# A new order of the engines' calls in the mixer's steps of a transformer layer with sliding attention and mLSTM

## The chip, the cores and the metric

The kernel runs on all 8 cores of one Trainium2 chip. Core c works on batch row c // 2 and on half c % 2 of its 8192 tokens, without exchange between cores. The metric is the device time of the slowest core in microseconds. It was 2180.59 us before the change (median of 3 runs, 2179.59 to 2180.7).

## The reference, cut to what matters

```
h = rmsnorm(x); proj = h @ w_in           # q, k, v | mq, mk, mv, mo, mi, mf | gates
attn = sliding_window_attention(rope(aq), rope(ak), av, sinks)      # window 128
mq, mk = silu(causal_depthwise_conv([mq, mk]))                      # width 4
cell = mlstm_chunkwise(mq, mk, mv, mi, mf)    # chunks of 128, a state carried from chunk to chunk
mlstm = sigmoid(mo) * head_rmsnorm(cell)
merged = sigmoid(g_a) * (attn @ w_ab) + sigmoid(g_m) * (mlstm @ w_mb)
x = x + rmsnorm(merged @ w_out)
x = x + rmsnorm((silu(h2 @ w_gate) * (h2 @ w_up)) @ w_ffn_out)      # h2 = rmsnorm(x)
```

## The kernel before, in words

There are two programs one behind the other: the mixer (everything up to `merged @ w_out`) and the FFN. The change touches only the mixer.

The mixer works on tiles of 256 tokens, two chunks of 128 each, in a software pipeline of steps `s`. Chunk numbers are `2 * t` and `2 * t + 1`.

The **first half** (steps -2 to 15) runs over the tokens that lie ahead of a core's own half. It only carries the mLSTM state: for tile t = s + 2 it turns the normalised tokens (`turn_h`), projects the gate inputs (`proj_kvg`) and the keys before the convolution (`proj_mqk(t, 2)` and `(t, 3)`), and sums the log gates (`cumsum`, `turn_ab`); for tile s it projects the values (`proj_tok("MV", ...)`) and adds to the state (`turn_mk`, `state_in`). Between the two lies a chain of small operations: `running_max` on DVE, `decay` on ACT, `to_spread` on DVE, `spread` on PE, `log_w` on DVE, `exp_w` on ACT, `weigh_v` on POOL. In this half POOL also casts the later weights (`cast`), one or two pieces a step. Step 14 is the first that prepares a tile of the core's own (`main`).

The **second half** (steps 16 to 33) does for tile s the attention (`scores`, `row_max` on DVE, `diagonal` on POOL, `scores_T`, `attend` on ACT, `band` on POOL, `values`, `norm` on DVE) and the cell (`cell_s`, `causal`, `cell_num`, `square_n`, `cell_floor`, `cell_scale` on POOL, `cell_out`), for tile s + 1 the projections and the convolution (`conv`, `tanh_c`, `silu`), for tile s - 1 the eight column blocks of gates and branches (`gates(v, ob)`, `branches(v, ob)`, `tanh_x`, `merge`, `merge_add`) and for tile s - 2 the last projection (`proj_out`). Step 16 has no gates, branches or output; in it POOL casts the last eight weight pieces, four before `cell_scale(32)` and four before `cell_scale(33)`.

What sets the order: each engine has its own list of calls for a step, written out by hand (`pe_mix`, `act_mix`, `dve_mix`, `pool_mix`), and runs it strictly in that order. The engines meet only at semaphores. PE's results lie in 8 banks of PSUM. Banks 6 and 7 are kept for `cell_num` and `proj_out`; every other call of PE takes the next of a ring of 6 (`take`), and waits until the engine that reads the bank has freed it. So each take waits for the reader of the result that was taken six takes before, and a new order on PE also gives every result another predecessor in its bank.

Two more facts on the code. ACT's table loads are placed by the compiler: in the first half there are two a step, one ahead of the `Ln` in `log_f` (L867) and one ahead of the first `tanh_c` (L858). And `fs[t % 2]`, which `log_w(t)` writes, is read by `state` of tile t - 2.

## Time and profile before

| | us |
|---|---|
| median of the runs shown | 2180.59 |
| the profiled execution | 2180.26 |
| its span (core 5, the slowest) | 2178.7 |
| other cores' spans | 2171.5 to 2178.0 |
| mixer, up to the first FFN matmul | 0 to 1242.6 |
| steady steps of the first half (spread to spread) | 13.5 to 15.6 |
| step 16 (spread to spread) | 55.5 |
| steady steps of the second half | 56.4 to 57.7 |

How to read it: a step is measured here from one `spread` matmul (L396) on PE to the next, since this is issued once a step. PE busy is the time in which at least one matmul runs; matmuls overlap, so a stretch that is all busy can still be slow, when the granted clock (PEclk, 1.00 is 2.4 GHz, 0.50 is 1.2 GHz) is low. Over the whole span PE is busy for 92%, DVE 46%, POOL 44%, ACT 38%.

### The profile page before, as it was taken

Reading aid. Unit: us, or ns where it says so; the run is one execution under the profiler, and the core shown is the slowest. Engines: PE = TensorE matmul, PEld = TensorE weight load, DVE = VectorE, ACT = ScalarE, POOL = GpSimd, SP = SyncE. Lnnn points to the kernel's source line nnn. Section 1 sums busy time; section 2 is a strip of 40 time slices with the busy share of each in tenths; the row PEclk is TensorE's granted clock in tenths of the full one; section 3 lists DMA queues with packets and bytes.
Section 4 is the critical chain, followed back from the end, with each engine's and each line's share of the span. In section 5 each row is a group of like instructions: output and inputs, shape, how many; then the busy total and the mean of one; then the engine's idle time right before and its main releaser. Section 6 shows DMA issues by size and latency. Waiting matters only on the chain. (4 is left out here: it accounts for less than half of the span.)

```text
span 2178.7 us, 44444 instructions; the slowest of 8 cores (2171.5 to 2178.7 us)
## 1 busy us (share of the span) xinstructions
PE 2008.0 (92%) x13473; PEld 1145.8 (53%) x13473; DVE 994.7 (46%) x2487; ACT 834.0 (38%) x1906; POOL 958.2 (44%) x1342
## 2 busy tenths in 40 slices
PE   2777767999999999999998799999999999999998
PEld 1444434666666666666665444444444444444443
DVE  4777755666666666666664121212222222212121
ACT  3677644455545444554444121222222222212111
POOL 2777687676666666766666202111110202020202
PEclk9888979999999999999999899999999999999999
DMA  7454332433333433331211491212020203030201
GB/s 204 154 156 156 107 123 59 81 81 76 81 80 86 90 90 91 81 90 50 71 60 50 155 283 56 68 39 78 20 97 11 97 11 106 10 104 13 78 1 58
DMA packets 102005, 185.22 MB, mean 85 GB/s; under 512 B 8720, under 2 KB 59280, under 8 KB 101648
## 3 DMA queue, kind: packets, MB, share of 16 engines
q1 hardware_dynamic: 75904, 165.08, 23.5%
q0 software_dynamic: 25872, 17.30, 6.4%
q8 instruction: 117, 1.92, 0.4%
q14 instruction: 112, 0.92, 0.2%
HBM read 166.11 MB, written 50.86 MB: 100 GB/s over the span
## 5 line engine op out<-in xcount | busy, mean ns | idle before, releaser
L330 PE MATMUL PS<-hT,arena 128*128 128x256 bf16 (+1 forms) x2816 | 351.3, 277 | 0.7 <-DVE arena L1054 0.5
L1942 DVE TENSOR_TENSOR f_actT<-f_sg,PS 128x512 bf16<-128x512 bf16 x176 | 120.9, 687 | 454.5 <-PE PS L1836 423.9
L330 PE MATMUL PS<-arena,hT 128*128 128x512 bf16 (+2 forms) x1536 | 311.2, 345 | 12.3 <-DVE cacc L1156 4.5
L1836 PE MATMUL PS<-hT,arena 128*128 128x512 bf16 x1408 | 310.0, 380 | 9.1 <-PEq L1673 9.1
L1836 PE MATMUL PS<-f_h2T,arena 128*128 128x512 bf16 x1408 | 306.5, 379 | 0.0
L1878 PE MATMUL PS<-arena,f_actT 128*128 128x512 bf16 x1408 | 305.2, 379 | 0.0
L330 PEld LDWEIGHTS PS<-hT,arena 128*128 128x128 bf16 x2816 | 275.1, 99 | 53.4 <-issue 4.9
L1906 ACT ACTIVATE f_sg<-PS 128x512 bf16<-128x512 f32 x176 | 104.3, 596 | 366.7 <-PE PS L1836 366.6
L1836 PEld LDWEIGHTS PS<-hT,arena 128*128 128x128 bf16 x1408 | 134.8, 96 | 176.7 <-issue 13.5
L1878 PEld LDWEIGHTS PS<-arena,f_actT 128*128 128x128 bf16 x1408 | 137.7, 98 | 166.2
L1836 PEld LDWEIGHTS PS<-f_h2T,arena 128*128 128x128 bf16 x1408 | 137.3, 98 | 163.3
L330 PEld LDWEIGHTS PS<-arena,hT 128*128 128x128 bf16 x1536 | 137.2, 103 | 132.8 <-issue 45.1
L1805 POOL TENSOR_SCALAR f_hst<-f_hst 128x1 f32<-128x1 f32 x28 | 5.3, 190 | 395.4 <-ACT f_h L1889 395.4
L851 ACT ACTIVATE arena<-PS 128x512 bf16<-128x512 f32 x128 | 76.2, 595 | 261.0 <-PE PS L330 259.4
L1953 DVE SCALAR_TENSOR_TENSOR f_r<-PS,f_yst,f_gains 128x512 f32<-128x512 f32 x64 | 45.1, 746 | 283.3 <-POOL f_yst L1813 283.3
L1811 POOL TENSOR_TENSOR f_yst<-f_yst 128x1 f32<-128x1 f32 x32 | 6.2, 193 | 359.1 <-ACT f_h L1921 359.1
L1156 DVE SCALAR_TENSOR_TENSOR cacc<-PS,convw_s,cacc 128x256 f32<-128x256 f32 x288 | 139.3, 484 | 32.2 <-DVE cacc L1156 1.4
L1921 ACT ACTIVATE f_h<-PS 128x512 bf16<-128x512 f32 x64 | 38.2, 597 | 275.3 <-PE PS L1878 275.3
L330 PE MATMUL PS<-arena 128*128 128x256 bf16 x1024 | 132.7, 273 | 0.0
L330 PE MATMUL PS<-arena,mergedT 128*128 128x512 bf16 x512 | 119.0, 386 | 10.8 <-DVE rsq L1269 7.5
L1255 DVE SCALAR_TENSOR_TENSOR prb<-arena,PS 128x512 f32<-128x512 bf16 x128 | 87.8, 686 | 79.6 <-ACT arena L851 37.4
L1540 POOL TENSOR_TENSOR mergedT<-prb 128x256 bf16<-128x256 f32 x128 | 92.2, 725 | 69.3 <-DVE prb L1255 69.1
(165 smaller groups left out, 2948.6 us busy)
## 6 DMA issues: line engine op xcount, KB each, us to landing
arena<-w_bf SPq DMA_DIRECT2D x33, 512.0 KB, 8.8
xb<-xp SPq DMA_DIRECT2D x32, 512.0 KB, 3.9
xb<-xm SPq DMA_DIRECT2D x32, 512.0 KB, 4.8
xr<-xm SPq DMA_DIRECT2D x32, 512.0 KB, 5.2
out<-xr SPq DMA_DIRECT2D x32, 512.0 KB, 3.7
f_xr<-out SPq DMA_DIRECT2D x32, 512.0 KB, 3.9
out<-f_xr SPq DMA_DIRECT2D x32, 512.0 KB, 2.7
f_xh<-out SPq DMA_DIRECT2D x28, 512.0 KB, 4.7
```

Source lines behind the costliest of these rows:

```text
L330: ins = e.matmul(out_ap, lhsT=l, rhs=r, start=(i == 0), stop=(i == n - 1))
L851: e.activation(out=tg[i % 2][:], in_=P[:, 0:2 * T1], func=AF.Tanh, scale=0.5).then_inc(f, 1)
L1156: ins = STT(out=y, in0=P[:, 1 + j:1 + j + T1], scalar=convw[:, m, j:j + 1], in1=y, op0=ALU.mult, op1=ALU.add)
L1255: STT(out=pr[i % 2], in0=tg[i % 2][:], scalar=1.0, in1=P[:, :], op0=ALU.add, op1=ALU.mult).then_inc(f, 1)
L1540: TT(out=mergedT[:, ob, :], in0=pr[i % 2][:, 0:T1], in1=pr[i % 2][:, T1:2 * T1], op=ALU.add).then_inc(mg_done, 1)
L1811: after(e.tensor_tensor(out=s[:, 2:3], in0=s[:, 0:1], in1=s[:, 1:2], op=ALU.add))
L1836: ins = e.matmul(RING[u % NR], lhsT=l, rhs=r, start=(i == 0), stop=(i == n - 1))
L1878: ins = e.matmul(RING[u % NR], lhsT=actT[:, jb, c * 128:(c + 1) * 128], rhs=Wfo[:, jb, nh * 512:(nh + 1) * 512], start=(jb == 0), stop=(jb ...
L1906: e.activation(out=sg[jb % 2][:], in_=RING[u % NR], func=AF.Silu).then_inc(rfree[u % NR], 1)
L1921: e.activation(out=h2[:, nh * 512:(nh + 1) * 512], in_=RING[u % NR], func=AF.Square, accum_out=yst[:, g % 8, nh:nh + 1]).then_inc(yssq, 1)
L1942: e.tensor_tensor(out=actT[:, jb, :], in0=sg[jb % 2][:], in1=RING[u % NR], op=ALU.mult).then_inc(rfree[u % NR], 1)
L1953: e.scalar_tensor_tensor(out=r2[nh], in0=RING[u % NR], scalar=yst[:, g % 8, 3:4], in1=gains2[:, 1, nh * 512:(nh + 1) * 512], op0=ALU.mult, ...
```

## The change

Nothing that is computed changes, and no instruction is added or dropped. The lists of calls of PE, ACT, DVE and POOL are put in another order in both halves. One wait is added in `log_w(t)`: from t = 2 on it waits until `state(2 * t - 3)` has freed its bank. SP's list (the loads and stores) is the same.

The core of the diff, first half, with the new order of each engine written out for a steady step (before, then after):

```
PE   before: turn_h, turn_mk, turn_h, state_in(2s-1), kvg, turn_mk, kvg, mqk 2, spread, MV, mqk 3, MV, state_in(2s), cumsum, turn_ab
PE   after:  turn_h, turn_mk, turn_h, kvg, state_in(2s-1), kvg, turn_mk, mqk 2, spread, mqk 3, MV, MV, cumsum, state_in(2s), turn_ab
ACT  before: evict_h x2, evict_kt x2, decay, square_x, log_f, evict_mv, square_x, tanh_c 2, evict_mv, tanh_c 3, exp_w
ACT  after:  square_x, evict_h x2, evict_kt, decay, evict_kt, log_f, exp_w, evict_mv, square_x, evict_mv, tanh_c 2, tanh_c 3
DVE  before: kvg, state(2s-1), to_spread, kvg, conv 2, log_w, head, conv 3, alpha, head, silu 2, state(2s), silu 3, running_max
DVE  after:  to_spread, kvg, kvg, state(2s-1), log_w, conv 2, conv 3, alpha, head, silu 2, head, state(2s), silu 3, running_max
POOL before: rstd_x, cast, weigh_v, rstd_x, keep, weigh_v, cast
POOL after:  keep, rstd_x, cast, weigh_v, rstd_x, weigh_v, cast
```

The core of the diff, second half:

```diff
 # PE
+                    if b:
+                        proj_tok("MV", 2 * t, C_MV)
+                        scores(2 * t)
                     if u < NT + 2:
                         turn_h(2 * u)
-                    if b:
-                        proj_tok("MV", 2 * t, C_MV)
-                        scores(2 * t)
                     if o:
                         proj_out(2 * w)
...
+                    if a:
+                        proj_kvg(2 * u + 1)
                     if o:
                         proj_out(2 * w + 1)
-                    if a:
-                        proj_kvg(2 * u + 1)
-                    if b:
+                    if b:
+                        proj_tok("MO", 2 * t, C_MO)
                         values(2 * t)
-                        proj_tok("MO", 2 * t, C_MO)
...
+                    if c:
+                        gates(v, 5)
+                    if a:
                         proj_mqk(u, 2)
                     if b:
                         cell_num(2 * t + 1)
+                    if c:
+                        branches(v, 5)
+                    if b:
+                        values(2 * t + 1)
                         proj_tok("MO", 2 * t + 1, C_MO)
-                    if c:
-                        gates(v, 5)
-                        branches(v, 5)
-                    if b:
-                        values(2 * t + 1)
...
 # DVE
                     if a:
                         running_max(u)
-                    if b:
-                        state(2 * t + 1)
-                    if a:
                         conv(u, 2)
+                    if c:
+                        merge(v, 5)
                     if b:
                         cell_floor(2 * t + 1)
-                    if c:
-                        merge(v, 5)
+                    if a:
+                        to_spread(u)
                     if b:
                         norm(2 * t + 1)
                     if a:
-                        to_spread(u)
                         rope_q(2 * u + 1)
                         conv(u, 3)
+                        log_w(u)
...
 # DVE, log_w
+                    if t >= 2:
+                        gone(("dC", 2 * t - 3))
...
 # POOL
                     if b:
                         cell_scale(2 * t)
                     if a:
                         add_q(2 * u)
-                    if b:
-                        carry(2 * t + 1)
-                    if NP < s < NT:
-                        convert(3 * (t - NP - 1) + 1)
+                        add_k(2 * u)
                     if c:
                         merge_add(v, 0)
```

On PE also: `cell_s(2t)` ahead of the second `turn_h`; `q` ahead of `gates 1`; `gates 3` ahead of `branches 3`, with `cell_s(2t + 1)` ahead of the second `MV`; `gates 4` ahead of `cumsum` and `branches 4`; `branches 6` ahead of `gates 6`; at the step's end `gates 7`, `branches 7`, `turn_ao`, `turn_mo`, `turn_qk`. On POOL also: `weigh_v` and `diagonal` ahead of `carry`; the first `rstd_o(2w + 1)` and the conversion ahead of `residual(2w + 1)`; `merge_add 4` and `5` behind `cell_scale(2t + 1)` and `add_q`; `floor_w` ahead of `merge_add 7`. On ACT `exp_w` goes between the last two `evict4`.

## Rows read from the trace of the kernel before

**Rows 1.** Windows, core 5: stretch, length, busy per engine, PEclk, DMA share, GB/s.

```profile
75.38:90.55 15.17, 12.64 (x88) 7.24 (x89) 10.74 (x36) 10.10 (x18) 12.05 (x16) 0.72 0.47 140
...
159.74:173.37 13.63, 10.70 (x88) 6.38 (x89) 10.73 (x36) 9.76 (x18) 10.43 (x12) 0.88 0.51 155
...
278.62:334.14 55.52, 35.71 (x262) 19.01 (x262) 31.11 (x87) 22.76 (x61) 49.20 (x46) 0.84 0.34 111
...
449.01:1073.41 624.40, 610.15 (x5215) 418.50 (x5215) 418.78 (x1123) 315.56 (x836) 428.65 (x633) 1.00 0.35 80
```

**Rows 2.** Chain of waits that ended last, its first long piece: start, us, what.

```profile
1242.64 23.74 PE PS L1836 x96
```

**Rows 3.** Waits of PE, 449 to 1073.4 us: us in total, times, longest.

```profile
PE PS L466 <- DVE cacc L1156: 4.3, 11, 0.7
PE PS L444 <- DVE mo_out L1244: 3.1, 11, 0.5
PE PS L396 <- DVE Rm L1139: 3.0, 11, 0.3
PE PS L330 <- DVE cacc L1156: 2.9, 11, 0.3
```

**Rows 4.** Timeline of DVE at the end of a steady step, second half.

```profile
842.33 1.66 DVE L1156 SCALAR_TENSOR_TENSOR cacc<-PS,convw_s,cacc 128x256 f32<-128x256 f32 x3
...
846.91 0.15 DVE L1139 TENSOR_TENSOR Rm<-hp,idf_s 4x8 f32<-4x8 f32 x1
```

**Rows 5.** Timeline of PE, a steady step of the first half.

```profile
160.16 3.29 PE L330 MATMUL PS<-arena,hT 128*128 128x512 bf16 x8
...
164.18 1.89 PE L330 MATMUL PS<-arena,hT 128*128 128x512 bf16 x8
...
166.23 0.39 PE L382 MATMUL PS<-lfp,trif_s 128*128 128x8 f32 x2
167.23 0.39 PE L388 MATMUL PS<-idf_s,ab 128*4 128x128 f32 x4 [0.60 <-DVE ab L1113]
...
173.37 0.59 PE L396 MATMUL PS<-Rm,sel_s 128*128 128x20 f32 x2 [1.46 <-DVE Rm L1139]
```

**Rows 6.** Timeline of ACT, the same step.

```profile
165.25 1.28 ACT L858 ACT_TABLE_LOAD   x1
...
166.54 0.42 ACT L858 ACTIVATE ctanh<-cacc 128x256 bf16<-128x256 f32 x1
...
166.87 0.58 ACT L824 ACTIVATE arena<-PS 128x512 bf16<-128x512 f32 x1
...
168.39 1.94 ACT L818 ACTIVATE hT<-PS 128x1024 bf16<-128x1024 bf16 x2 [0.54 <-PE PS L343]
...
171.86 1.06 ACT L810 ACTIVATE arena<-xb 128x1024 bf16<-128x1024 f32 x1
```

**Rows 7.** Timeline of DVE and POOL, the same step.

```profile
160.49 3.24 POOL L1435 TENSOR_SCALAR arena<-xr,gpre_s 128x512 bf16<-128x512 f32 x2
...
162.08 1.19 DVE L1066 TENSOR_SCALAR arena<-xb,xrs 128x1024 bf16<-128x1024 f32 x1
...
166.94 0.75 DVE L1066 TENSOR_SCALAR arena<-xb,xrs 128x1024 bf16<-128x1024 f32 x1
...
167.61 0.41 DVE L1164 SCALAR_TENSOR_TENSOR arena<-ctanh,cacc 128x256 bf16<-128x256 bf16 x1
...
169.13 0.57 DVE L1120 TENSOR_REDUCE hp<-PS 4x1 f32<-4x128 f32 x2
...
171.67 0.15 DVE L1131 TENSOR_TENSOR mst<-hp 4x1 f32<-4x1 f32 x1
...
173.07 0.15 DVE L1139 TENSOR_TENSOR Rm<-hp,idf_s 4x8 f32<-4x8 f32 x1
```

**Rows 8.** Timeline of PE, steps 14, 16 and 17: idle before an instruction, in brackets.

```profile
275.99 0.58 PE L368 MATMUL PS<-idb_s,qkr 128*128 128x128 bf16 x4 [4.73 <-POOL qkr L1474]
...
314.95 0.58 PE L444 MATMUL PS<-idb_s,mo_out 128*128 128x128 bf16 x4 [10.65 <-DVE mo_out L1244]
...
354.83 0.40 PE L489 MATMUL PS<-vb,arena 128*128 128x65 bf16 x8 [0.74 <-POOL arena L1495]
356.00 0.40 PE L489 MATMUL PS<-vb,arena 128*128 128x65 bf16 x8 [0.77 <-POOL arena L1495]
```

More of the change, by code:

```diff
@@ L573, in pe_mix @@
                         scores(2 * t)
+                    if u < NT + 2:
+                        turn_h(2 * u)
                     if o:
                         proj_out(2 * w)
+                    if b:
+                        cell_s(2 * t)
                     if u < NT + 2:
@@ L604, in pe_mix @@
                     if c:
+                        gates(v, 1)
                         branches(v, 1)
@@ L658, in pe_mix @@
                         turn_ao(2 * t + 1)
+                        turn_mo(2 * t + 1)
                     if a:
@@ L989, in act_mix @@
                         square_n(2 * t)
+                    if s + 2 < NT + 2:
+                        square_x(2 * s + 5)
                     if a:
@@ L1027, in act_mix @@
                         evict_qk(2 * u + 1)
-                        tanh_c(u, 3)
-                        exp_w(u)
             def dve_mix(e):
@@ L1297, in dve_mix @@
                     if a:
+                        kvg(2 * t)
                         kvg(2 * t + 1)
+                    if s > 0:
+                        state(2 * s - 1)
                     if main:
@@ L1302, in dve_mix @@
                         rope_q(2 * t + 1)
+                    if s + 1 >= 0:
+                        log_w(s + 1)
+                    if main:
+                        conv(t, 1)
                         silu(t, 0)
-                        conv(t, 1)
                     if a:
                         conv(t, 2)
-                    if s + 1 >= 0:
-                        log_w(s + 1)
-                    if nx:
-                        head(2 * nx)
                     if a and not main:
+                        conv(t, 3)
+                    if main:
+                        silu(t, 1)
                         conv(t, 3)
@@ L1314, in dve_mix @@
                         alpha(t)
-                    if main:
-                        silu(t, 1)
-                        conv(t, 3)
+                    if nx:
+                        head(2 * nx)
+                    if a:
+                        silu(t, 2)
                     if nx:
                         head(2 * nx + 1)
-                    if a:
-                        silu(t, 2)
                     if b:
                         state(2 * s)
+                    if a:
+                        silu(t, 3)
                     if s == NP - 1:
@@ L1348, in dve_mix @@
                         kvg(2 * u + 1)
+                    if b:
+                        norm(2 * t)
                     if o:
@@ L1380, in dve_mix @@
                         head(2 * s + 5)
+                    if a:
+                        alpha(u)
                     if c:
                         merge(v, 4)
-                    if a:
-                        running_max(u)
                     if b:
@@ L1387, in dve_mix @@
                     if a:
+                        running_max(u)
                         conv(u, 2)
-                    if b:
-                        cell_floor(2 * t + 1)
                     if c:
@@ L1576, in pool_mix @@
                     if main:
+                        add_q(2 * t)
                         add_k(2 * t)
-                        add_q(2 * t)
-                        add_k(2 * t + 1)
+                    if a:
+                        keep(t + 1)
                     if nx:
                         rstd_x(2 * nx)
+                    if main:
+                        add_k(2 * t + 1)
+                    if t == NP - 1:
+                        add_k(2 * t + 1)
                     if j0 < j1:
@@ L1585, in pool_mix @@
                         weigh_v(2 * s)
+                    if main:
+                        add_q(2 * t + 1)
                     if nx:
                         rstd_x(2 * nx + 1)
-                    if a:
-                        keep(t + 1)
-                    if t == NP - 1:
-                        add_k(2 * t + 1)
                     if b:
@@ L1613, in pool_mix @@
                     if b:
+                        carry(2 * t)
                         band(2 * t)
@@ L1650, in pool_mix @@
                         weigh_v(2 * t + 1)
+                    if c:
+                        merge_add(v, 2)
+                    if b:
+                        carry(2 * t + 1)
                         band(2 * t + 1)
```

136 lines of the change are left out of this document (63 added, 73 removed).

## The prediction

> **What bounds the kernel now.** I read the chain of waits first. From 1242.64 us on it consists of PE's matmuls of the FFN [rows 2], which the change doesn't touch: those 936 us stay. What can move is the mixer, 0 to 1242.6 us. Its stages have different limits, so I read it in windows [rows 1].
>
> In the second half, eleven steps from 449.01 to 1073.41 us take 624.40 us, 56.8 us each. PE is busy for 610.15 of it at a granted clock of 1.00. All that an order of calls can win here is the 14.25 us in which PE stands, 1.30 us a step. The waits say where: 0.39 us a step at `scores(2t+1)` (L466) and 0.28 at `turn_mo` (L444), 0.27 at `spread` (L396), 0.26 at a projection that waits for a convolution to free its bank (L330 behind L1156) [rows 3].
>
> The first half is another matter. A steady step takes 13.63 us, and no engine is full: PE 10.70, DVE 10.73, POOL 10.43, ACT 9.76 us [rows 1]. It is bound by latency, along a loop through all engines, and the granted clock is 0.88 there, once 0.72 with a step of 15.17 us. The timeline shows the low clock in one place: the first values projection behind `spread` takes 3.29 us, the second, of the same eight matmuls, 1.89 [rows 5]. PE has had little to do for 7 us before it. So a slow stretch costs 3.29 - 1.89 = 1.4 us a step. The 13 steps from 61.73 to 245.19 us take 14.1 us each on the mean.
>
> Between them lies step 16, 55.52 us, with POOL busy for 49.20 [rows 1]: it casts weights, and PE stands 10.65 us for what comes behind four casts [rows 8].
>
> **The change part by part.** No work is added, so each part is a wait that goes, stays or comes.
>
> *Second half, steady steps.* I walk through PE's new list with the durations of the trace and note for each take who frees the bank of six takes before.
> The wait at the projection goes: `q(2u+1)` now takes the bank of `gates 5`, freed by `tanh_x 5` long before; the bank of `mqk 2`, whose convolution ends at 842.33 + 1.66 = 843.99 us [rows 4], passes to `mqk 3`, 1.7 us later on PE. Gain 0.26.
> The wait at `spread` goes: `to_spread` is moved ahead of `norm` on DVE, which is 1.4 us of work, and its last operation now ends at 846.91 + 0.15 [rows 4] only 0.3 us too late. Gain 0.27.
> The waits at `turn_mo` and `scores(2t+1)` stay. Their chain is `cell_num`, `square_n`, `cell_floor`, `cell_scale`, `cell_out`, `conv 1`, and between `cell_num` and `turn_mo` PE has the same five calls as before, in another order; `scores` still takes the banks of `mqk 1` and `gates 2`. Bounds: all of the 0.67 us kept, or 0.2 won because `rope_q` comes earlier; I take none.
> What could come in its place: `cell_s(2t+1)` now needs two banks of `scores` at once, the second freed by the third of `row_max`'s four reductions (I get 829.5 us against 830.1 needed, 0.6 us to spare); `proj_out(2w)` needs `merge_add 7`, now behind `floor_w`, with some 0.7 us to spare; `values` behind `MO` moves `norm` and so `scale_out(2w+1)`, which frees bank 6 for `cell_num` with 0.5 us to spare. If one of these covers is gone the wait costs what is missing, up to about 0.5 us a step, and the gain is gone with it. Moved work of POOL (`carry(2t+1)` 1.0 us ahead of `band`, the DMA issue of 0.7 us behind `merge_add 3`) lies in PE's long calls.
> Steps 17 to 30 are 14: 14 x 0.53 = **7.4 us less**. Bounds: 0 and 14 x 1.30 = 18.
>
> *Step 17.* `values` waited 0.74 + 0.77 us for `band` [rows 8]. Now 1.73 us of `MO` lie ahead of it: 1.5 us won. But `cell_s` and `turn_h` come earlier behind `scores` and wait longer for `row_max`, some 0.5 us more. Net 1 us less (bounds 0 and 2).
>
> *Steps 14 to 16.* The 4.73 us in which PE waited for `add_q(33)` behind a cast [rows 8] go, as `add_q` comes ahead of that cast, but DVE is full there and `spread` waits for its `running_max` anyway; `to_spread` ahead of `state` gives 0.6 to 0.8 us. The casts of step 16 stay ahead of `cell_scale`; `add_k` (0.45 us) goes behind it, and `scores` comes a little earlier. Together 2 us less (bounds 0 and 5).
>
> *First half.* Three things are won: `cumsum` no longer stands behind `state_in`, which now covers most of the 0.60 us for which `turn_ab` waited [rows 5]; `to_spread` comes ahead of `kvg` and `state`, 0.9 us earlier; and `mqk 3` ahead of the values lets both convolutions run in one stretch. But both `tanh_c` are put behind both `evict_mv`, and with them their table load. I write the new loop from the end of the second `MV`:
> ACT: `evict_mv` 0.15 + 0.5, table load 1.28, `tanh_c 2` 0.42 [rows 6], some 2.5 us with the handovers. Before, this load ran at 165.25, while PE was still in that projection. DVE: `silu 2` 0.33, `head` 0.7 (1.19 when POOL casts at the same time, which is the case at 162.08 [rows 7] and will be here), `state` 0.5, `silu 3` 0.35 to 0.7, `running_max` 171.82 - 169.13 = 2.7 us or 2.3 without POOL, then 0.24 and 0.39 for `to_spread` and 0.15 to PE. Sum 7.5 to 8.6, I take 8.2. Before it was 173.37 - 166.1 = 7.3 us. The heads used to lie half in slack; now both are behind `alpha`, the first in the shadow of the table load, the second not.
> On the other side, from `spread` to the end of the second `MV`, nothing goes or comes: the same 24 matmuls, 6.3 us with the slow stretch on the values, 4.6 without.
> A second path is as long: `square_x` (1.06 + 0.1) now stands ahead of both `evict_h` (1.94) [rows 6], and behind them follow `kvg`, `turn_mk` and `mqk 2` (0.35 + 0.12 + 0.95): 2.5 + 0.4 + 1.15 + 1.94 + 0.15 + 1.4 = 7.5 us at the full clock, 8.3 at the half.
> So a step is 8.2 + 4.6 = 12.8 us if the values run at the full clock and 8.2 + 6.3 = 14.5 if they don't. PE's sparse stretch gets longer and sparser, so the slow clock won't vanish; it may come earlier, on `mqk 2`, where most of it is hidden by DVE's path (13.4). I expect a mixture, 14.4 us against 14.1 before: 13 x 0.3 = **4 us more**. Bounds: 13 x (12.8 - 14.1) = 17 less, and 13 x (15.5 - 14.1) = 18 more (15.5 as in the step of 15.17 [rows 1], a little longer).
>
> The added wait in `log_w` stands right behind the `state` that it waits for, and `spread` comes later still: nothing, at most 0.1 us a step, with the two convolutions queued behind it.
>
> A rule on that table load. The row shows 1.28 us, and `tanh_c` starts 165.25 + 1.29 us, at once behind it [rows 6]. The Trainium skill, "ScalarE: Activation LUTs", section "What ACT_TABLE_LOAD costs", puts a switch at 1.28 us plus some 1.38 us of drain. By the row the load costs what the sum has. By the rule, now that it stands in the loop, it would cost 1.38 us more in each of the 13 steps, 18 us, and the forecast would be 2192. The trace shows no such gap, so I give that 0.03.
>
> *Sum.* -7.4 - 1 - 2 + 4 = -6.4 us. The profiled execution took 2180.3 us with a span of 2178.7, and 2180.3 - 6.4 = 2173.9; the median of the runs shown is 0.3 us above it: **2174**.
>
> **The rivals.**
> *A, the first half gets slower by more than the second wins.* The place is the table load and the second `head` between `evict_mv` and `running_max`. For it: ACT, DVE and PE all have their work of the loop behind one event, and the values keep the slow clock. Against it: `to_spread` comes 0.9 us earlier. Price: 14.5 + 0.6 for a second slow stretch in some steps, 15.0 against 14.1, 12 us; with -10.4 from the rest +2, with the second half at half its gain +5, and at the bound of 18 us +8: 2182 to 2189, say 2186. It decides from a step of 14.9 us on, where the sum crosses zero. Chance 0.19, and 0.03 for the rule's drain above, 2192.
> *B, new waits take the place of the two removed.* The slacks of 0.5 to 0.7 us are worked out, not seen. Then the second half wins 0 to 3 us, and -3 + 4 - 2 gives 2179. For it: POOL is slower next to DVE by 30% (1.19 against 0.75 us shows the same thing on DVE). Chance 0.20.
> *C, the first half speeds up as well.* The values run at the full clock, or the slow stretch falls on hidden work: 13.3 us a step, 13 x 0.8 = 10 us less; -10.4 - 10 gives 2160. Against it: PE idles more ahead of `spread`, not less. Chance 0.13.
>
> **How the numbers follow.** The forecast has 0.45, with its own range of 2169 to 2178. About 0.2% or 4.4 us is what a measurement of this kernel can tell from no change, so faster is below 2176.2 and slower above 2185. Faster: 0.37 of the forecast's 0.45, all of C (0.13) and 0.02 of B, 0.52. Slower: 0.14 of A and 0.03 of the rule, and 0.02 for a mishap I don't see, 0.19. The rest, 0.29, is no change. The range of 2160 to 2188 leaves out the lower half of C and the end of A.
>
> **What would show it.** In the waits of PE in the second half: L396 behind L1139 and L330 behind L1156 gone, L444 and L466 still there with 0.3 and 0.4 us, 56.3 us a step. If new names stand there (L422 behind L1191, L330 behind L1540 or L1269), B is right. In the first half: the table load of L858 behind the second `evict_mv`, `silu 2` waiting for `tanh_c`, steps of 13.4 to 14.5 us, and the 3.29 us moved or split. Steps of 15 us and a granted clock under 0.8 there mean A, steps near 13 us C. Step 16 keeps its wait of some 10 us. The FFN must take the same time. The forecast is wrong if the table load isn't in the loop, for instance because `exp_w` makes the compiler place a third one, 1.28 us, or none at that place.

## The result, and the profile after

The changed kernel is **slower by 0.38%**: 2190.89 us (median of 20 runs) against 2180.17 us (median of 20) for the kernel before, ratio 1.0038 with a 95% interval of 1.0020 to 1.0055. (The medians are of all 20 runs; the ratio is that of the means of the runs kept, which one short run pulls down.) The forecast of 2174 us was wrong in its sign, and the time lies outside its range. Runs in which a whole die is held at a lower clock are left out of every ratio, range and count from here on; 14 runs of the changed kernel remain, thirteen between 2184.0 and 2191.9 us, and one of 2162.6. That one run is the first hint: the kernel can be 0.8% faster than before, and hardly ever is.

The spans of the profiled execution (2184.02 us), by core:

```profile
core: us from the first to the last instruction, mean granted TensorE clock
core 0: 2161.3 us, clock 0.962
core 1: 2156.1 us, clock 0.964
core 2: 2159.4 us, clock 0.963
core 3: 2153.0 us, clock 0.966
core 4: 2167.1 us, clock 0.955
core 5: 2170.4 us, clock 0.945
core 6: 2182.5 us, clock 0.952
core 7: 2176.5 us, clock 0.955
```

Before, all eight lay between 2171.5 and 2178.7. Now five are at 2153 to 2167, and the metric counts the worst. In the other 13 of the 14 runs the pairs (0,1), (2,3), (4,5) and (6,7) are each either at 2153 to 2164 us or, 22 times of 52, at 2186 to 2190, always both cores of a pair together. The profiled run has one long pair too, (6,7), at 2176.5 and 2182.5, and its pair (4,5) lies between, at 2167 and 2170.

Windows of core 6, the slowest (columns as in [rows 1]): the first half, the eleven steady steps that answer to 449.01:1073.41 of [rows 1], the FFN up to its last tile, and the rest.

```profile
60.60:245.10 184.50, 138.38 (x1146) 91.00 (x1145) 134.02 (x446) 126.74 (x234) 142.08 (x149) 0.82 0.48 154
446.58:1054.95 608.37, 602.26 (x5216) 416.17 (x5215) 424.00 (x1123) 318.16 (x836) 427.40 (x634) 1.00 0.37 83
1221.90:2035.80 813.90, 813.90 (x3924) 372.25 (x3925) 176.40 (x236) 188.64 (x350) 113.36 (x191) 1.00 0.22 73
2035.80:2176.70 140.90, 137.86 (x526) 56.89 (x523) 21.35 (x31) 18.93 (x40) 14.64 (x23) 0.81 0.09 30
```

The second row shows a gain larger than the one forecast: 608.37 us where it was 624.40. The fourth shows what the forecast had no place for: a granted clock of 0.81, constant over the stretch, which the trace of before has nowhere, for the last 140.9 us of the FFN. (Core 7 has it for 134 us, from 2036 us on. Cores 4 and 5 have it in the first half, in pieces, and lose 9 to 11 us there.) The end of the chain of waits says the same in the code's terms (start, us, what):

```profile
1997.20 37.99 PE PS L1889 x176
2035.19 92.26 PE PS L1847 x352
2127.45 46.23 PE PS L1889 x176
```

The same 176 matmuls of L1889 take 37.99 us at the full clock and 46.23 at 0.81, a ratio of 0.82.

By stages, each core on its own clock, means over the eight cores (the first half of after over the six cores that have no stretch in it; spread n to spread m):

| stage | before | after | new first half alone | new second half alone |
|---|---|---|---|---|
| first half, spread 1 to 14 | 180.8 | 183.5 | 183.2 | 177.9 |
| steps 14 to 17, spread 14 to 18 | 146.7 | 146.6 | 150.2 | 142.1 |
| second half, spread 18 to 31 | 738.9 | 719.1 | 737.5 | 719.2 |
| spread 31 to the FFN | 112.0 | 112.3 | 111.4 | 111.0 |
| FFN, without a stretch at 0.81 | 936.1 | 934.5 to 936.1 | 935.3 | 936 |
| FFN, with one | none | 958.0 and 960.6 | none in the profile | 963 to 964 |

The mixer of a normal core is 17 us shorter. The two kernels of the last columns are the experiments to which we come now.

### The profile page after: what moved, and what is told of

It reads as the page before. It is cut to its first block and busy times, and to the rows that moved or that the text cites. A ratio compares the mean times of both kernels' runs of the same rounds, so it can differ in the third digit from the quotient of the medians.

```text
span 2182.5 us, 44474 instructions; the slowest of 8 cores (2153.0 to 2182.5 us)
## 1 busy us (share of the span) xinstructions
PE 2017.8 (92%) x13473; PEld 1155.5 (53%) x13473; DVE 995.0 (46%) x2487; ACT 837.5 (38%) x1906; POOL 958.7 (44%) x1342
## 5 line engine op out<-in xcount | busy, mean ns | idle before, releaser
L330 PE MATMUL PS<-hT,arena 128*128 128x256 bf16 (+1 forms) x2816 | 360.4, 284 | 0.0
L1847 PE MATMUL PS<-f_h2T,arena 128*128 128x512 bf16 x1408 | 322.8, 393 | 0.0
L1847 PE MATMUL PS<-hT,arena 128*128 128x512 bf16 x1408 | 310.1, 380 | 9.4 <-PEq L1684 9.4
L1889 PE MATMUL PS<-arena,f_actT 128*128 128x512 bf16 x1408 | 313.4, 386 | 0.0
L330 PEld LDWEIGHTS PS<-hT,arena 128*128 128x128 bf16 x2816 | 279.6, 102 | 59.2 <-issue 10.0
L330 PE MATMUL PS<-arena,hT 128*128 128x512 bf16 (+2 forms) x1536 | 294.5, 337 | 17.3 <-ACT hT L820 16.0
L1847 PEld LDWEIGHTS PS<-f_h2T,arena 128*128 128x128 bf16 x1408 | 141.1, 101 | 175.7 <-issue 53.2
L1889 PEld LDWEIGHTS PS<-arena,f_actT 128*128 128x128 bf16 x1408 | 139.6, 99 | 172.5 <-issue 27.1
L1847 PEld LDWEIGHTS PS<-hT,arena 128*128 128x128 bf16 x1408 | 134.9, 96 | 177.1 <-issue 13.8
L1472 POOL TENSOR_TENSOR arena<-arena,ew 128x516 bf16<-128x516 bf16 x64 | 67.3, 1052 | 94.9 <-ACT arena L826 89.7
```

The costliest lines, as they stand in the source:

```text
L330: ins = e.matmul(out_ap, lhsT=l, rhs=r, start=(i == 0), stop=(i == n - 1))
L1472: TT(out=Vp[g % 2][:, :, 0:129], in0=mvb[g % 2][:, :, 0:129], in1=bc(ew[t % 2][:, 0, c * 4:c * 4 + 4], 2, 129), op=ALU.mult).then_inc(vp_d ...
L1847: ins = e.matmul(RING[u % NR], lhsT=l, rhs=r, start=(i == 0), stop=(i == n - 1))
L1889: ins = e.matmul(RING[u % NR], lhsT=actT[:, jb, c * 128:(c + 1) * 128], rhs=Wfo[:, jb, nh * 512:(nh + 1) * 512], start=(jb == 0), stop=(jb ...
```

## The experiments

The first eight experiments ran on one chip, the next four on a second, the next four on a third and the last two on a fourth, with runs of the kernel before beside them on each. Which chip the result above comes from is not on record. By a stretch I mean a time in which a core's granted clock is 0.81, by a long pair one that a stretch makes some 27 us longer, and by a clean run one without a long pair.

### Which half brings what

`first_only` has the new lists of calls for steps -2 to 15 and the old ones from step 16 on, `second_only` the reverse; both have the new wait in `log_w`.

```diff
 # pe_mix, act_mix, dve_mix, pool_mix
 for s in range(-2, NP):        # first_only: new order    second_only: old order
...
 for s in range(NP, NT + 2):    # first_only: old order    second_only: new order
```

> The new order in the first half alone, the old one in the second. In the changed kernel a core takes either about 2155 to 2162 us or about 2187 to 2190 us; the long ones run the FFN's last tile at a granted clock of 0.81. Theory L (what trips the 0.81 is how dense PE was in the 800 us of the second half before the FFN): no core at 0.81, all cores within 1% of the kernel before, 2180 to 2185 us, as the first half took the same 184 us from spread to spread. Theory E (the 0.81 comes when the FFN starts some 20 us earlier, whatever was saved): not here either, as nothing is saved. Rival F (the first half sets it, for instance by bringing the cores into step with each other): some cores 25 us longer, 2205 to 2210 us.

> The new order in the second half alone. Theory L and theory E: the mixer is 17 to 20 us shorter, and pairs of cores fall to 0.81 in the last tile, so 2185 to 2190 us with cores at 2160 beside it. Rival F: no core at 0.81, all cores at 2158 to 2163 us.

Measured. `first_only`: ratio 1.0076 (1.0034 to 1.0118), its runs in two clusters, five at 2182.7 to 2184.7 and six at 2206.9 to 2210.3. `second_only`: 0.9945 (0.9910 to 0.9981), four runs at 2155.3 to 2155.9 and five at 2177.3 to 2184.3. The lower clusters give +3 us for the first half and -25 for the second, against 2180.6 of before, -22 together; the one clean run of the changed kernel is at -18. The upper ones are a penalty of much the same size on top of either, 22 to 29 us. So a long run needs neither the new second half nor the new first half in particular, which I had not expected: I looked for the cause in what one half does.

Six cores of the profile of `second_only` show the penalty. Windows of core 6 (columns as in [rows 1]):

```profile
1204.00:1210.20 6.20, 2.67 (x7) 1.05 (x8) 0.00 (x0) 0.00 (x0) 0.34 (x2) 0.50 0.47 143
1210.40:1215.00 4.60, 4.60 (x23) 2.07 (x22) 0.69 (x1) 2.48 (x3) 0.00 (x0) 1.00 0.98 366
1215.40:1376.40 161.00, 161.00 (x645) 68.26 (x644) 30.18 (x40) 31.41 (x58) 17.37 (x30) 0.81 0.45 137
1377.00:1500.00 123.00, 123.00 (x595) 56.47 (x594) 26.74 (x36) 28.99 (x54) 17.37 (x30) 1.00 0.15 52
```

The FFN's first matmul starts at 1207.5, while the clock is still at the half. At 1210.2 the full clock is back, 2.7 us into the FFN; at 1215.2 it falls to 0.81, which is neither of the two levels of 1.2 and 2.4 GHz, stays there for 161.5 us and comes back although the load is the same. PE is "busy" in every microsecond, yet only 645 matmuls are done in 161 us, where a core of the kernel before does 788 in 162: (1 - 0.81) x 161 is 30 us, and the FFN's length grew by 27. (Of the missing 3 us about half is the earlier return: cores of after with the early return and no stretch there have an FFN of 934.5 us in place of 936.) The other five cores fall 6.6 to 9.2 us behind the FFN's first matmul, both cores of a pair within 0.3 us.

The Trainium skill, "TensorE: Matmul & The Clock Gate", section "Seeing it yourself", describes a peak-current limiter that takes a whole die to 13/16 within about 5 to 20 us of a third core's dense matmuls, and holds it while the load lasts. The level and the 7 to 9 us agree with these rows. That it takes the die, and for as long as the load lasts, does not: here it takes pairs, for 161 us, and in the kernel before all eight cores run the FFN's matmuls at 1.00 for some 921 us, from the return of the full clock to the last of them.

### Is it the boundary or the load?

Between the mixer's last matmul and the FFN's first PE rests for 9.1 to 9.5 us in the four kernels so far. Three kernels change what lies at that point, one (`after_brk`) the FFN's last tile, and one (`after_midrest`) the load far ahead.

```diff
 # after_delay: 8 extra operations of POOL between mixer and FFN (second_rest: 3, on second_only)
+for i in range(8):
+    after(TS(out=mergedT[...][:, 0:1024], in0=prb[...], scalar1=1.0, scalar2=None, op0=ALU.mult))
 # after_brk: pauses of wide matmuls in the FFN's last tile
+if jb in TP_AT and ti + 1 == NT2:
+    for k in range(8): e.transpose(PT[:, k * 128:(k + 1) * 128], idb2[:], idb2[:])
 # after_midrest: 36 small operations of POOL in step 24
 # after_warm: filler for PE in the rest ahead of the FFN
+P, B, f = take(("warm", 0))
+for i in range(40):
+    e.matmul(P[:, 0:512], lhsT=mergedT[:, i % 8, 0:128], rhs=mergedT[:, 0:2, :], start=True, stop=True)
```

The additions to POOL overwrite a part of `mergedT`, those of `after_midrest` a scratch tile of their own; the filler's results are thrown away.

> The changed kernel with eight more POOL operations on 1024 columns, some 22 us, between the mixer and the FFN, in which PE stands. Theory E (start time of the FFN) and a theory in which the load of the mixer is forgotten after a rest of 20 us: no core at 0.81, and 2160 + 20 = about 2180 us. Theory L with a long memory (the mean load over many hundred us counts): 20 us in 1700 are 1%, so the 0.81 may still come, 2205 to 2210 us. Rival N (only the last tile's own load counts, whatever came before): 0.81 stays in all, 2205 to 2210 us.

2185.9 us is the median of the runs (2184.2 to 2186.7, one of 2193.5), ratio 1.0027 (1.0016 to 1.0039). PE rests for 31.2 us, the FFN starts some 24 us later, and no core of the profile has the 0.81; no pair of 24 is long. That is a clean run, 2162.6, plus the 24, above the 2180 expected because the rest grew by more than 20. The added rest costs nearly what the stretch would.

> The changed kernel with 4 x 8 transposes of an identity in the FFN's last tile, at the four places where the seven other tiles have theirs; they cost 1.8 us. Rival N2 (the last tile trips it because its matmuls run without a break, unlike those of the other tiles): no 0.81, all cores at 2157 to 2164 us, faster than the kernel before by 16 us or more. Theories L, E and F: the 0.81 stays in the last tile, 2187 to 2192 us.

2191.4 us (2189.6 to 2192.4), ratio 1.0046 (1.0032 to 1.0059), 11 of 24 pairs long. Two pairs of the profile are at 0.81, from 1227 and 1229 us on, for 162 us behind the FFN's start, so the pauses in the last tile were at the wrong place. But for the pauses this is the changed kernel, so it also serves as its measurement on this chip. The late stretch of the profile of after, on which I had built this, shows in no other profile at that size, and it stays unexplained.

> The changed kernel with 36 more small POOL operations, some 20 us, in step 24, ahead of weigh_v and diagonal, so that PE stands for about 20 us in the middle of the second half and not ahead of the FFN. In the kernel with the rest ahead of the FFN most undisturbed runs had no core at a clock of 0.81 (2184 to 2187 us). Theory H (the mean load over the whole run trips it): the same here, most at 2160 + 20 = 2180 us. Theory B (what counts is what comes right ahead of the FFN's start): the 0.81 comes as in the changed kernel, most runs at 2205 to 2212 us.

2192.2 us (2187.6 to 2193.6), ratio 1.0043 (1.0024 to 1.0062). The rest in step 24 cost more than meant: the FFN starts at 1246 to 1255 us, some 28 later. All cores are equally late (2178 to 2192), no pair of 32 stands out, and no core has the 0.81. So the time is about that of a clean run, 2162.6, plus the 28. It also changed the boundary without being near it: the full clock now returns 5.5 to 6.0 us into the FFN on all cores. This run alone can't tell load from boundary.

> The changed kernel with 40 matmuls of 512 columns at the end of the mixer's PE list, in the 9.4 us in which PE waits for the last stores, so that PE goes into the FFN without a rest. Theory S (the step from an idle PE to a dense one trips the 0.81): no core at 0.81 in the FFN, all at 2157 to 2165 us, 15 us or more faster than the kernel before. Theory B and theory H (PE gets too little rest, not too much): it stays or comes on more cores, 2185 to 2195 us.

2161.5 us, all four runs between 2161.2 and 2162.1, ratio 0.9903 (0.9869 to 0.9938), no 0.81 on any core. Windows of core 7, from 6 us ahead of the FFN's start (1226.4) on: the clock no longer falls between mixer and FFN.

```profile
1220.00:1240.00 20.00, 19.49 (x91) 8.56 (x90) 3.31 (x5) 4.71 (x7) 3.09 (x5) 1.00 0.60 206
1240.00:1400.00 160.00, 160.00 (x784) 73.64 (x783) 37.89 (x50) 38.99 (x69) 18.36 (x33) 1.00 0.43 133
```

More work on PE right ahead of the FFN, and no stretch: a denser load there isn't what sets it off. `after_brk`, on the same chip and with 11 of 24 pairs long, is 30 us slower.

> The new order in the second half alone (2155.7 us without the 0.81, 2177 to 2184 with it, 4 runs to 6) with three more POOL operations, 8 us, between mixer and FFN. Theory B (a rest ahead of the FFN keeps the clock up): nearly all runs at 2163 to 2166 us, faster than the kernel before by 15 us and steadier than without the rest. Rivals H and S: the same mixture as without it, 8 us later, 2164 and 2186 to 2192 us.

2162.4 us (2159.3 to 2164.5), ratio 0.9906 (0.9873 to 0.9939), no pair of 20 long, no 0.81. The FFN starts some 12 us later (PE rests 16.6 us), and the runs are 7 us longer than the clean ones of `second_only`. On this chip a rest of 16.6 us kept the stretch off as well as none did.

### The table load in the first half

> The changed kernel, but in the first half ACT runs tanh_c 2, with the table load ahead of it, before the second evict_mv. Theory T (the table load of 1.28 us stands in the loop of a first-half step, behind the second values projection): the load now runs while PE is still in that projection, silu 2 no longer waits 1.4 us for tanh_c, and the 13 steps from the second spread to the fifteenth fall from 184.5 us by 0.5 to 1.0 us each, to 172 to 178 us. Rival W (the granted clock sets the step, which locks to it whatever the loop needs): the steps stay at 13.6 to 13.9 us, 182 to 185 us in all. The FFN is as in the changed kernel in both.

```diff
+                    if a and not main:
+                        tanh_c(t, 2)
                     if b:
                         evict_mv(2 * s + 1)
```

Timeline of ACT (start, us, engine, line, operation): the load stands ahead of the second `evict_mv` again.

```profile
162.94 1.28 ACT L860 ACT_TABLE_LOAD   x1
164.24 0.42 ACT L860 ACTIVATE ctanh<-cacc 128x256 bf16<-128x256 f32 x1
164.56 0.58 ACT L826 ACTIVATE arena<-PS 128x512 bf16<-128x512 f32 x1
```

Spread 1 to 14 takes 179.1 us where the changed kernel takes 183.5, a little outside the 172 to 178 that was expected and outside the rival's 182 to 185 as well; it is what the old first half takes (177.7 to 180.8 in the profiles without a stretch in it). Steps 14 to 17 take 144.1 in place of 146.6: 7 us from one call. The time is 2183.0 (2182.1 to 2183.5), ratio 1.0005 (0.9981 to 1.0029), because 10 of 24 pairs are long; its two cores without a stretch in the profile have spans of 2151.2 and 2145.9 us.

### The moment of the return

The profiles so far, read side by side, showed where the stretch comes and where not. In the kernel before the full clock comes back 5.4 to 6.0 us behind the FFN's first matmul on every core; on the cores that enter the stretch it comes back after 2.6 to 3.8 us. The profile of `first_only`, a clean run, lies just above that, at 3.8 to 4.0 us on seven cores. Which of these it is hangs on little: the clock falls 4.3 to 4.8 us ahead of the FFN's first matmul before, and 4.0 us ahead on the cores 1, 2, 3 and 7 of after, whose full clock is back after 2.8 (no core of this profile has a stretch at the boundary). A window of core 2 of before, from fall to return (its FFN starts at 1235.4):

```profile
1231.20:1241.20 10.00, 5.75 (x14) 2.05 (x15) 0.00 (x0) 1.88 (x2) 1.16 (x2) 0.50 0.58 197
```

and of core 7 of after (its FFN starts at 1218.6), with the time behind the return:

```profile
1214.60:1221.30 6.70, 2.74 (x7) 1.05 (x8) 0.00 (x0) 0.00 (x0) 0.84 (x2) 0.50 0.43 142
1221.50:1230.00 8.50, 8.50 (x41) 3.78 (x40) 1.38 (x2) 3.66 (x5) 0.00 (x0) 1.00 1.02 377
```

So the next kernels move that moment alone, both ways, and repeat the filler on two other versions.

> The old first half, the new second half, and 40 filler matmuls of 512 columns at the end of PE's list for the mixer (extra work, thrown away), in the time for which PE otherwise rests before the FFN. Theory T (the new second half wins 24 us everywhere; what hides it is a stretch at 0.81 of the clock that some pairs of cores enter 7 to 9 us after the FFN's first matmul, set off by the fall and return of the clock at that boundary): no stretch on any core, every run within 2 us of 2155.5, the value of the shortest runs of the same kernel without filler. Rival U (the stretch follows from the denser mixer, and the one clean run with filler was chance): a part of the runs at 2178 to 2184 again.

2152.3 us (2151.7 to 2153.6), ratio 0.9867 (0.9848 to 0.9886), no 0.81. This is the fastest version of all, 1.3% below the kernel before, and 3 us under the clean runs without filler.

> The kernel before with the same 40 filler matmuls in PE's rest ahead of the FFN. It tells whether the filler itself shortens anything. Theory T: the kernel before has no stretch at 0.81, so the filler gives only what the half clock in the FFN's first 5.4 to 6 us costs, 2.5 to 3 us: 2177 to 2178. Rival U: 2180 to 2181, nothing. Rival V (the filler gives something else, such as weights that come earlier): under 2170.

2177.6 us (2175.4 to 2178.5), ratio 0.9985 (0.9975 to 0.9995). The FFN is 933.2 us long where it was 936.1: the filler itself is worth these 3 us, the FFN's opening at the full clock, and no more.

> The kernel before with one more operation of POOL, about 2.7 us, between mixer and FFN (it overwrites a part of the merged tile), so that PE rests 12 instead of 9.4 us. In all profiles so far a pair of cores entered the stretch at 0.81 behind the FFN's start only where both its cores had the full clock back within 3.7 us of the FFN's first matmul (8 of 11 such pairs); in the kernel before it comes back at 5.4 to 6.0 us. The shift of 2.7 us should move the return to 2.8 us. Theory P (the moment of the return decides): the kernel before now enters the stretch too, in at least half its runs, at 2206 to 2212, the rest at 2183. Theory U (the load of the mixer ahead of it decides): 2183 in every run, no stretch.

2181.5 us (2179.7 to 2182.6, one of 2195.1), ratio 1.0008 (0.9996 to 1.0020). The return came at 4.2 to 4.3 us on seven cores and not at 2.8, as the operation lengthened PE's rest by 1.6 us only. No pair is at 0.81 behind the boundary (cores 0 and 1 are for 18 and 12 us at the very end). The condition wasn't met, so this tells little. The one longer run has cores 2 and 3 at 0.81 for 100 us in all between 50 and 210 us, in the first half, as cores 4 and 5 have in the profile of after: it comes in pieces there, and makes the FFN of these cores start 17 us later here and 11 in after.

> The old first half, the new second half, and half of such an operation, about 1.4 us, between mixer and FFN. The full clock, which came back 2.7 to 3.7 us behind the FFN's first matmul in the pairs that entered the stretch, should come back at 4.2 to 5 us. Theory P (the moment of the return decides): no stretch, every run at 2156.5 to 2158. Theory U (the load ahead decides; 8 us of rest were enough to lower it, 1.4 are not): most runs at 2178 to 2184 as without the operation.

2156.1 us (2155.8 to 2156.8), ratio 0.9886 (0.9870 to 0.9902). The rest is 0.3 us longer than in `second_only`, the return comes at 5.4 to 5.8 us, and no pair of 12 is long. But this ran on another chip than the first eight experiments, and `second_only`, the kernel without this operation, hadn't run on it.

> The kernel with the new second half alone once more, beside the three others, as a control: whether the stretch at 0.81 shows on this chip at all. In the earlier runs 8 of 36 pairs of cores were 27 us long. All theories: runs at 2155 to 2156 and at 2177 to 2184, and the full clock back 2.6 to 3.7 us behind the FFN's first matmul on the cores that enter the stretch. If no run is long, the chip decides too, and what the last four kernels showed without a stretch proves less.

2153.8 to 2157.8 us, ratio 0.9892 (0.9878 to 0.9906). On this third chip no run is long, but two pairs of the profile do enter the stretch, and leave it after 5.9 and 6.3 us. So a stretch doesn't last 161 us on every chip. Both pairs have the full clock back after 5.8 to 5.9 us on one core or both, and the two pairs with an early return on both cores stay at 1.00: on this chip the moment of the return doesn't sort them.

> The kernel before with two more operations of POOL between mixer and FFN, 2.8 and 1.1 us long, of which 2.9 us lengthen PE's rest (one alone lengthened it by 1.6 and brought the return from 5.9 to 4.2 us). The return of the full clock should now come at 2.8 to 3.0 us. Theory P (the moment of the return decides): some pairs of the kernel before enter the stretch, its runs at 2183.5 or 2209 to 2211. Theory U (the load of the mixer decides): all runs at 2182 to 2184, no core at 0.81.

```diff
+after(TS(out=mergedT[...][:, 0:1024], in0=prb[...], ...))
+after(TS(out=mergedT[...][:, 0:384], in0=prb[...][:, 0:384], ...))
```

2181.7 us (2179.0 to 2185.2), ratio 1.0008 (0.9999 to 1.0018). The rest is 12.0 us, the return at 2.8 to 3.0 us on all eight cores as meant, and three pairs fall to 0.81, for 6 to 15 us, as stretches are on this chip. Windows of core 6, whose FFN starts at 1238.3:

```profile
1241.20:1249.40 8.20, 8.20 (x39) 3.64 (x38) 1.38 (x2) 3.24 (x5) 0.00 (x0) 1.00 0.97 353
1249.60:1257.10 7.50, 7.50 (x31) 3.08 (x29) 2.57 (x3) 1.56 (x4) 0.76 (x2) 0.81 0.99 274
1257.40:1400.00 142.60, 142.60 (x698) 65.53 (x697) 32.00 (x43) 34.02 (x62) 17.38 (x30) 1.00 0.46 135
```

> The changed kernel with one operation of POOL of 1.5 us between mixer and FFN, of which 0.2 to 0.4 us lengthen PE's rest. That was enough with the new second half alone to bring the return from 2.8 to 5.5 us. Theory P: the return at 5.4 to 6 us on all cores, no stretch, all runs at 2162 to 2164, against 2188 to 2192 of the changed kernel. Theory U: most runs at 2188 to 2193 still.

2164.6 us (2163.1 to 2164.8), ratio 0.9931 (0.9917 to 0.9945). The return is at 5.9 us on seven cores, but one pair falls to 0.81 all the same, 14 to 15 us behind the FFN's start, for 4.7 us. So a return at 5.4 us or later doesn't keep the stretch off everywhere.

> The changed kernel with tanh_c 2 and its table load ahead of the second evict_mv in the first half, and with the 40 filler matmuls in PE's rest ahead of the FFN. Theory T: both gains add up. The changed kernel with filler took 2161.5; the move of tanh_c was worth 4.6 us in the first half by the traces: 2157, about 1% under the kernel before, every run within 2 us. Rival: the move is worth less in time than in that stretch, as the second half starts out of another state: 2160 to 2162. It is not expected to beat the old first half with filler, 2152.

2154.5 us (2153.1 to 2155.0), ratio 0.9884 (0.9870 to 0.9898). 7 us under `after_warm`, where 4.6 were expected: the steps 14 to 17 gained too, 144.1 us for 146.4. The old first half stays 2 us ahead.

> The same kernel as before_phase on another chip if there is one. There three pairs of the kernel before entered the stretch at 0.81, which they had never done, but left it after 6 to 15 us, as the control did (6 us), so that the time told nothing. Where a stretch lasts 161 us as in the first eight experiments, theory P (the moment of the return sets it off) expects runs at 2207 to 2212 beside runs at 2181. Theory U: none over 2186. If this chip, too, has short stretches or none, it stays open.

On a fourth chip: 2206.4 and 2207.9 us, ratio 1.0124 (1.0107 to 1.0142), with ten runs of the kernel before at 2178.2 to 2181.6 beside it. The old order of calls now has the penalty. Windows of core 2, between the return and the stretch, in it and behind it:

```profile
1242.40:1246.40 4.00, 4.00 (x20) 1.79 (x19) 0.69 (x1) 2.20 (x3) 0.00 (x0) 1.00 1.00 397
1248.00:1410.00 162.00, 162.00 (x648) 68.65 (x647) 30.07 (x40) 31.91 (x58) 17.41 (x30) 0.81 0.44 133
1411.00:1500.00 89.00, 89.00 (x432) 41.09 (x431) 18.12 (x24) 19.94 (x38) 12.48 (x21) 1.00 0.10 36
```

Its spans by core:

```profile
core 1: 2180.5 us, clock 0.974
core 2: 2202.6 us, clock 0.962
core 3: 2204.8 us, clock 0.956
core 4: 2203.3 us, clock 0.962
core 5: 2201.7 us, clock 0.957
core 6: 2177.0 us, clock 0.973
```

In the same stretch of time the kernel before does 779 matmuls on this core, not 648:

```profile
1248.00:1410.00 162.00, 161.53 (x779) 74.23 (x786) 37.87 (x50) 39.51 (x71) 18.86 (x34) 1.00 0.43 129
```

> The same kernel as after_rest_half on another chip if there is one. There one pair entered the stretch with the return at 5.9 us, for 5 us. Theory P in its strong form (a return at 5.4 us or later keeps it off): all runs at 2162 to 2165 even where the stretch lasts 161 us. Weak form (it only makes it rarer): a few runs at 2188 to 2192, fewer than 13 of 14 as of the changed kernel. Theory U: nearly all at 2188 to 2192.

On the same fourth chip: 2162.8 to 2164.8 us, ratio 0.9927 (0.9912 to 0.9941), no pair of 16 long, no core at 0.81, the return at 5.9 to 6.0 us on seven cores. A row of core 2, whose FFN starts at 1225.7, from fall to return:

```profile
1221.60:1231.40 9.80, 5.73 (x14) 2.05 (x15) 0.00 (x0) 1.88 (x2) 2.10 (x3) 0.50 0.44 149
```

The changed kernel without that operation didn't run on this chip. If it is as on the chip of the result, with 23 of 56 pairs long, it would show none in 16 by chance less than once in a thousand times (33/56 to the 16th is 0.0002, for independent pairs).

**What follows.** The last two kernels point in both directions: 2.9 us more rest give the old order the penalty, with runs of the kernel before beside it on the same chip, and 0.3 us more go with its absence in the new one, there without such a control. The length of the rest itself doesn't sort the kernels: 9.1 us go with the stretch or without it, 10.7 without, 12.0 with it, 16.6 and 31.2 without.

Over all 80 pairs of the profiles, of 21 in which both cores had the full clock back within 3.8 us of the FFN's first matmul 13 fell to 0.81 behind it; of 43 where it came later on one core or both 3 did, each for 5 to 6 us; of 16 where the clock didn't fall between mixer and FFN, none. The limit of 3.8 us was drawn after the first profiles and has no room above it: three pairs of `first_only` have both cores back at 3.8 to 4.0 us and stayed at 1.00. And the chips differ. On the third, where stretches are short, it was 3 of 6 early pairs and 3 of 6 late ones, so nothing there speaks for the moment of the return. On the others it was 10 of 15 early pairs and none of 37 late ones. So an early return makes the long stretch likely; it isn't the whole condition, since 5 of those 15 escaped.

## Why the prediction was wrong

**The failed step is the first one**, on PE's matmuls of the FFN, "which the change doesn't touch: those 936 us stay". They stay in work, not in time: on the pairs with a long stretch the FFN takes 958 to 966 us. Nothing in the sum, nor in any rival, had a price for work that isn't edited. It had named its own test, "The FFN must take the same time", and that is what failed.

**The second half** was right in mechanism and mis-sized. The waits at `spread` and at the projection are gone, those at `turn_mo` and `scores` are left and smaller. Waits of PE from 446.6 to 1055 us in after, beside [rows 3]:

```profile
PE PS L466 <- DVE cacc L1163: 2.8, 11, 0.6
PE PS L444 <- issue: 1.3, 8, 0.2
PE PS L444 <- DVE mo_out L1251: 1.0, 3, 0.5
```

But a step is 1.46 us shorter ((624.40 - 608.37) / 11), not 0.53, and that is more than all of the idle time that I had taken as the bound, 1.30. The windows say why: idle fell from 14.25 us [rows 1] to 608.37 - 602.26 = 6.11, by 8.1 us, and *busy* fell as well, from 610.15 to 602.26, by 7.9, for the same matmuls (5215 and 5216 records) at the same clock. The record of a matmul outlasts its slot in the pipeline (on a core of before at the full clock 788 of the FFN's matmuls are done in 162 us, 0.21 each, while the profile of after gives a single one of the first form of L1847 380 ns), so of each gap behind such a matmul the first 0.17 us or so count as busy, and a shorter gap isn't in the waits at all. That is an estimate: the idle gaps in these windows went from 60 to 34, which at 0.17 us each is 4.4 us of the 7.9; the rest would be stalls too short to show as idle, and no run separates them. The bound of 18 us for 14 steps was no bound: spread 18 to 31 alone gained 19.8. So the mechanism was right and the term of -7.4 us was mis-sized: it measured -19.8 for spread 18 to 31 alone. Rival B, new waits, didn't happen.

**Steps 14 to 17** were forecast at -3 us. The new second half alone brings -4.6 in the table, but that profile is the odd one: its six cores with a stretch have 141.5 us, its other two 144.0, as has every core in the four other profiles of this order. So it is worth -2.7, near the forecast. With the new first half, which runs up to step 15, it is -0.1. This interplay was in no step of the sum, and `pre_act` shows what it is: with `tanh_c(t, 2)` moved forward, the call that puts the table load in the loop, these steps take 144.1 us. By the new first half alone they take 3.5 us more than before.

**The first half** was right in mechanism, and near in size: +4 forecast, +2.7 by the two profiles from spread 1 to 14, +3 in the time of `first_only`. The profile of before is at the upper end, as its cores lie between 177.9 and 183.5 us. The means of all profiles without a stretch in it are 177.7 to 180.8 us for the old first half and 183.2 to 184.9 for the new one, which is nearer +5. Waits of PE, and then of DVE, in after (60.6 to 245.1 us, columns as in [rows 3]):

```profile
PE PS L343 <- DVE arena L1071: 28.8, 14, 2.5
PE PS L330 <- ACT hT L820: 9.7, 13, 1.0
PE PS L412 <- POOL arena L1472: 6.0, 13, 0.5
```

```profile
DVE arena L1171 <- ACT ctanh L860: 18.0, 13, 1.4
DVE d L1152 <- PE PS L396: 8.1, 11, 2.0
```

`silu` (L1171) waits 1.4 us in each of the 13 steps for the `tanh_c` behind the table load, as the forecast said. The timeline shows the loop, and the slow clock moved off the values (3.62 us for 16 matmuls; 3.29 for 8 in [rows 5]) to `mqk 2`, 1.89 us for 8 matmuls, with the granted clock at 0.50 from 183.4 to 186.8 us:

```profile
173.56 3.62 PE L330 MATMUL PS<-arena,hT 128*128 128x512 bf16 x16
...
183.93 1.89 PE L330 MATMUL PS<-hT,arena 128*128 128x260 bf16 x8
```

and of ACT:

```profile
177.94 1.28 ACT L860 ACT_TABLE_LOAD   x1
179.24 0.72 ACT L860 ACTIVATE ctanh<-cacc 128x256 bf16<-128x256 f32 x2
```

The activation starts 0.02 us behind the load. So the 1.38 us of drain, which the Trainium skill ("ScalarE: Activation LUTs", section "What ACT_TABLE_LOAD costs") adds to a load and by which the last rival came to 2192 us, isn't there. That its 2192 us lie next to the measured time is luck. `pre_act` confirms the term: moving that one call out of the loop gives 4.4 us back in the first half and 2.5 behind it.

**The sum.** Of the mixer: +2.7 - 0.1 - 19.8 + 0.3 = -16.9 us by stages, where the forecast had -6.4; the one clean run of after is 17.6 below the median before. On top of that come some 28 us for the slowest pair in twelve of fourteen runs, and 21 in the profiled one.

**What stays open.** Why an early return of the clock brings the lower level: on two chips the runs show that it often does, not how. Why the third chip has short stretches only, after early and late returns alike. Which part of the new order shifts the fall of the clock by the half microsecond. The late stretch of cores 6 and 7 in the profile of after, at 2036 us, far from any rest. And whether the pairs of the timed runs fell at the boundary: no trace shows that, though what was changed at the boundary made the long runs vanish.

## What to carry to other kernels

This is a program of eight cores that passes from one dense stage to another over a rest of several microseconds. In such a program, look at the granted clock of every core behind the rest, not of the slowest alone, before you call a reordering ahead of it bad. Try to keep PE busy over the rest: here that cost nothing, since PE waits anyway, and was worth 3 us even without a stretch. Time several executions and read the spans by core: here two clusters of times, with pairs of cores moving together, were the clock and not a wait. And a bound taken from PE's idle time was too low here, 1.30 us a step against a gain of 1.46, because in a row of pipelined matmuls a stall also hides in the record of the matmul before it.

## What the runs showed of the hardware

There is a third level of the granted clock, 0.81, on pairs of cores. Behind the FFN's start both cores of a pair enter it within 0.3 us, and it lasts for 160.7 to 162.5 us on two chips and for 5 to 15 us on another. It comes 6.5 to 9.2 us behind the FFN's first matmul on the first two and 10 to 16 us behind it on the other. It also showed elsewhere: in the first half in pieces (cores 4 and 5 of after, 2 and 3 of `before_rest1`) and for 134 and 141 us up to the end of the FFN (cores 6 and 7 of after). Neither the load alone (the kernel before has no stretch in its profile, and of its 80 runs beside the experiments one alone, 2197.6 us, is over 2184) nor a rest alone (16.6 and 31.2 us gave none) brings it on.
